# First attention: the key/value modulation group summed on VectorE, and the gated output weights one head step earlier

### Which function is being tuned?

```python
mod = silu(c) @ ada_w[l] + ada_b[l]                  # six vectors of 1024 a layer
h = modulate(x, sh_a, sc_a)                          # x * (1 + scale) + shift
o = fox_attention(q, k, v, logf)                     # layer 0: 16 heads of 64
y = from_heads(o) @ fox_w_o[0]
x = layer_norm(ALPHA * x + (1 + g_a) * y)            # after the first attention
x = layer_norm(ALPHA * x + (1 + g_f) * grouped_moe(modulate(x, sh_f, sc_f)))
kv_sh, kv_sc = split(silu(c) @ kv_ada_w + kv_ada_b)  # the group that the change moves
kv = modulate(x, kv_sh, kv_sc) @ kv_w                # read in layer 1
```

### What does the change do?

Group 3 is made by `share` and `mod_sum` instead of `mod_product`. Its sums go to the tile `h`, its row to a part of `gbc` instead of `mrow`. VectorE does the eight steps of each of the four quarters in pieces: during head steps 2, 3, 4 and 9, after the last head, and, for quarters 2 and 3 whole, after `fold_cols(1)` and the clearing of the tiles. TensorE takes `mod_sum(3)` between the output projections of the two row blocks. The turning of the row into columns and the folding with the norm's weights move into the second pair of experts. `gate_weights` runs in head steps 5, 6, 7 and 8, one half piece each, instead of 5, 6 and twice in 8, and the first halves of the output projection are spread to match.

```diff
-    MROW = {1: 0, 2: 1, 3: 0, 4: 2, 5: 0, 6: 1}
+    MROW = {1: 0, 2: 1, 4: 2, 5: 0, 6: 1}
...
+        hsum = h[:, :, :].rearrange("p b (a n) -> p (b a) n", a=2)
...
-        SUMS = {1: 1, 2: 2, 5: 3, 6: 4}
+        SUMS = {1: 1, 2: 2, 3: 3, 5: 4, 6: 5}
+        def mod_in(gi):
+            return gbc[:, 1, 512:D] if gi == 3 else mrow[:, MROW[gi], :]
...
             def mod_row_out(gi):            # ScalarE
+                if gi == 3:
+                    act.wait_ge(mod_mm, SUMS[3])
+                    act.wait_ge(gr_r, 2)
...
                 for i in range(PAIRS):      # VectorE, experts
+                    if l == 0 and i == 1:
+                        mod_cols(3, 7)
+                        fold_cols(2)
...
                 if p >= 3:                  # VectorE, head steps
                     pair_out(p - 3)
-                if p in (5, 6):
-                    gate_weights(0, 0, p - 5)
-                if p == PAIRS_H:
-                    gate_weights(0, 1, 0)
-                    gate_weights(0, 1, 1)
-            nothing_added()
+                if p in (2, 3):
+                    share(3, 0, range(3 * p - 6, 3 * p - 3))
+                if p == 4:
+                    share(3, 0, (6, 7))
+                    share(3, 1, (0,))
+                if 5 <= p <= PAIRS_H:
+                    gate_weights(0, (p - 5) // 2, (p - 5) % 2)
+                if p == PAIRS_H + 1:
+                    share(3, 1, (1, 2, 3))
+            share(3, 1, (4, 5, 6, 7))
             mod_cols(2, 4)
             gate_row(1, 5)
-            mod_cols(3, 7)
             fold_cols(1)
+            nothing_added()
+            share(3, 2)
+            share(3, 3)
             post_norm(0)
...
             for p in range(PAIRS_H):        # TensorE
-                if p == PAIRS_H - 1:
-                    pe.wait_ge(q_ev, PAIRS_H)
-                    mod_product(3, range(0, 2))
...
-            out_weights(0, 2)
+            out_weights(0, 1)
             out_part(0, 0, 0, range(0, 4))
...
             fox_values(PAIRS_H - 3)
-            mod_product(3, range(2, 4))
+            out_weights(0, 3)
+            out_part(0, 0, 1, range(0, 4))
...
             out_part(0, 1, 0, range(0, 4))
-            mod_product(3, range(4, 6))
             fox_values(PAIRS_H - 1)
-            mod_product(3, range(6, KC))
-            out_weights(0, 4)
-            for b in range(NB):
-                out_part(0, b, 1, range(0, 4))
-            pe.wait_ge(o_ev, PAIRS_H)
+            out_part(0, 1, 1, range(0, 4))
             turn_mod(2, 4)
+            pe.wait_ge(o_ev, PAIRS_H)
             spread_gate(1, 5)
-            turn_mod(3, 7)
-            for b in range(NB):
-                for s_ in range(2):
-                    out_part(0, b, s_, range(4, KC))
+            out_weights(0, 4)
+            for s_ in range(2):
+                out_part(0, 0, s_, range(4, KC))
+            mod_sum(3)
+            for s_ in range(2):
+                out_part(0, 1, s_, range(4, KC))
```

More of the change, by code:

```diff
@@ L744, in mod_row_out @@
             def mod_row_out(gi):
+                if gi == 3:
+                    act.wait_ge(mod_mm, SUMS[3])
+                    act.wait_ge(gr_r, 2)
                 for n in N_ADA[gi]:
                     spent(act, n)
-                a.activation(mrow[:, MROW[gi], :], ps[:, mod_bank(gi), :], ACT.Copy).then_inc(mod_row, 1)
+                a.activation(mod_in(gi), ps[:, mod_bank(gi), :], ACT.Copy).then_inc(mod_row, 1)
             def turned(m):
@@ L962, in share @@
                     dve.wait_ge(mod_mm, SUMS[gi - 1])
-                weigh(dve, d, heap, gi, j, acc[:, j, :], ks)
+                weigh(dve, d, heap, gi, j, (hsum if gi == 3 else acc)[:, j, :], ks)
             def mod_rows(gi):
@@ L1393, in experts @@
                 overflow_tables(l)
-                if l == 0:
-                    fold_cols(2)
                 for i in range(PAIRS):
@@ L1562, in mod_sum @@
                     pe.wait_ge(q_ev, PAIRS_H + 5)
+                elif gi == 3:
+                    pe.wait_ge(q_ev, PAIRS_H)
                 for j in quarters:
-                    mm = t.matmul(ps[32 * j:32 * j + 32, mod_bank(gi), :], ones[:, 0:32], acc[:, j, :],
+                    mm = t.matmul(ps[32 * j:32 * j + 32, mod_bank(gi), :], ones[:, 0:32], (hsum if gi == 3 else acc)[:, j, :],
                                   start=True, stop=True)
@@ L1597, in turn_mod @@
                 for kk in range(4):
-                    mm = t.transpose(ps[:, bank, kk * P:(kk + 1) * P], mrow[:, MROW[gi], kk * P:(kk + 1) * P], ident[:, :])
+                    mm = t.transpose(ps[:, bank, kk * P:(kk + 1) * P], mod_in(gi)[:, kk * P:(kk + 1) * P], ident[:, :])
                 mm.then_inc(mt_mm, 1)
@@ L1619, in turn_stream @@
                         pe.wait_ge(xn_r, 4 * norm + 2 * b + s_ + 1)
-                        if norm == 1 and b and s_:
-                            pe.wait_ge(mod_row, 4)
+                        if norm < 2 and b and s_:
+                            pe.wait_ge(mod_row, 3 + norm)
                         for k in range(4 * s_, 4 * s_ + 4):
@@ L1919, in experts @@
                         pe.wait_ge(tab_s, l + 1)
+                    if l == 0 and i == 1:
+                        turn_mod(3, 7)
                     pe.wait_ge(tp_ev, q + 1)
@@ L1933, in experts @@
                         gate_up(i, 0, lambda k: xw[:, 0, k, 0:CAP], 4, range(KC))
+                    if l == 0 and i == 1:
+                        pe.wait_ge(mc_r, 3)
                     overflow(i, 0)
@@ L2040, in _ @@
             out_part(0, 1, 0, range(0, 4))
-            mod_product(3, range(4, 6))
             fox_values(PAIRS_H - 1)
-            mod_product(3, range(6, KC))
+            out_part(0, 1, 1, range(0, 4))
+            turn_mod(2, 4)
+            pe.wait_ge(o_ev, PAIRS_H)
+            spread_gate(1, 5)
             out_weights(0, 4)
-            for b in range(NB):
-                out_part(0, b, 1, range(0, 4))
-            pe.wait_ge(o_ev, PAIRS_H)
-            turn_mod(2, 4)
-            spread_gate(1, 5)
-            turn_mod(3, 7)
-            for b in range(NB):
-                for s_ in range(2):
-                    out_part(0, b, s_, range(4, KC))
+            for s_ in range(2):
[3 more added lines that the diff above has]
+                out_part(0, 1, s_, range(4, KC))
             turn_stream(0)
```

### What did one profiled run look like?

The page is one execution under the profiler, slowest core; times in us unless marked ns, Lnnn a source line. Parts: engine busy times, 40 slices in busy tenths (PEclk is TensorE's granted clock), DMA queues, the critical chain, the costliest instruction groups (busy, mean ns, idle before and its releaser), DMA issues.

```text
span 855.8 us, 11311 instructions
## 1 busy us (share of the span) xinstructions
PE 779.6 (91%) x3800; PEld 375.8 (44%) x3800; DVE 375.5 (44%) x964; ACT 130.5 (15%) x355; POOL 76.7 (9%) x149
## 2 busy tenths in 40 slices
PE   6899999999999899877949999999999988999784
PEld 3584576445333333322316747754533333333231
DVE  2185876546622222222135967755663213222205
ACT  1002143102200000000002103550320010000000
POOL 1000000011200000000004000121220010000000
PEclk9899999999999999988969999999999999999998
DMA  8999995195899899999999899722579988999991
GB/s 350 431 421 433 427 377 235 50 408 231 338 427 427 334 427 426 426 427 427 426 428 423 330 431 421 324 99 77 218 302 427 427 343 371 402 425 425 426 419 70
DMA packets 23412, 304.62 MB, mean 356 GB/s; under 512 B 2720, under 2 KB 3232, under 8 KB 5280
## 3 DMA queue, kind: packets, MB, share of 16 engines
q1 hardware_dynamic: 22752, 303.14, 84.9%
q10 hardware_dynamic: 576, 0.40, 0.1%
HBM read 302.49 MB, written 1.05 MB: 355 GB/s over the span
## 4 chain that ended last, share of the span: by engine, by line
PE 73%; DMA 16%; DVE 6%; ACT 2%; issue 1%; POOL 1%; DVEq 0%; POOLq 0%; ACTq 0%
PE ps L1844 12%; DMA ring<-in_moe_w_up_dram 9%; PE ps L1646 7%; PE ps L1675 7%; PE ps L1659 6%; PE ps L1852 6%; PE ps L1759 6%; PE ps L1866 5%; PE ps L1857 4%; DMA spare<-in_moe_w_up_dram 4%; DMA ring<-in_ada_w_dram 3%; PE ps L1550 2%; PE ps L1876 2%; PE ps L1827 2%; PE ps L1571 1%
## 5 line engine op out<-in xcount | busy, mean ns | idle before, releaser
L1844 PE MATMUL ps<-ring,hT 128*64 128x512 f32 x288 | 133.9, 620 | 13.9 <-DMA spare<-in_moe_w_up_dram 9.1
L1845 PE MATMUL ps<-ring,hT 128*64 128x512 f32 x224 | 101.8, 607 | 0.0
L1348 DVE TENSOR_TENSOR arena<-arena,ps 128x256 f32<-128x256 f32 (+1 forms) x32 | 11.9, 372 | 191.2 <-ACT arena L858 111.4
L432 DVE SCALAR_TENSOR_TENSOR spare<-ring,csig,spare 128x512 f32<-128x512 f32 x112 | 84.2, 752 | 3.8
L1844 PEld LDWEIGHTS ps<-ring,hT 128*64 128x64 f32 x288 | 39.9, 143 | 99.3 <-issue 99.3
L1857 PE MATMUL ps<-arena 128*128 128x512 f32 x144 | 66.5, 605 | 3.2 <-DVE arena L1357 3.2
L1646 PE MATMUL ps<-hT,ring 128*128 128x256 f32 x256 | 58.4, 392 | 1.5 <-ACT hT L730 1.5
L1852 PE MATMUL ps<-ring,arena 128*64 128x512 f32 x128 | 58.4, 598 | 0.2 <-DVE arena L1350 0.2
L1853 PE MATMUL ps<-ring,arena 128*64 128x512 f32 x128 | 58.4, 598 | 0.0
L1659 PE MATMUL ps<-ring,hT 128*128 128x512 f32 x128 | 55.9, 595 | 0.0
L1646 PEld LDWEIGHTS ps<-hT,ring 128*128 128x128 f32 x256 | 50.4, 198 | 8.9 <-ACT hT L730 1.6
(11 more groups left out here) (310 smaller groups left out, 1052.2 us busy)
## 6 DMA issues: line engine op xcount, KB each, us to landing
ring<-in_moe_w_gate_dram SPq DMA_DIRECT2D x26, 2048.0 KB, 17.1
ring<-in_moe_w_up_dram SPq DMA_DIRECT2D x26, 2048.0 KB, 15.8
ring<-in_ada_w_dram SPq DMA_DIRECT2D x24, 2048.0 KB, 14.6
ring<-in_moe_w_down_dram SPq DMA_DIRECT2D x24, 2048.0 KB, 13.4
ring<-in_fox_w_in_dram SPq DMA_DIRECT2D x6, 2048.0 KB, 20.3
spare<-in_moe_w_up_dram SPq DMA_DIRECT2D x6, 2048.0 KB, 16.0
stream<-in_moe_w_gate_dram SPq DMA_DIRECT2D x6, 2048.0 KB, 18.5
ring<-in_kv_ada_w_dram SPq DMA_DIRECT2D x4, 2048.0 KB, 14.5
```

The costliest lines, as they stand in the source:

```text
L432: ins = alu.scalar_tensor_tensor(out=dst, in0=w[:, k, :], scalar=csig[:, k:k + 1], in1=dst, op0=ALU.mult, op1=ALU.add)
L1844: t.matmul(ps[0:CAP, bank, :], lhs(k), wcols(ng)[:, k, :], start=(k == 0), stop=(k == KC - 1))
L1845: mm = t.matmul(ps[CAP:P, bank, :], lhs(k), wcols(nu)[:, k, :], start=(k == 0), stop=(k == KC - 1))
```

### What were the times without the change?

| | |
|---|---|
| median of three runs | 857.95 us (856.23 to 858.1) |
| the profiled execution | 857.49 us, span 855.8 us |
| TensorE matmul busy | 779.6 us, 91% |
| VectorE busy | 375.5 us, 44% |
| DMA, main queue | 303.14 MB, 84.9% of 16 engines |
| mean granted TensorE clock | 0.974 |
| chain that ended last, by engine | PE 73%, DMA 16%, DVE 6% |
| TensorE ones-matmuls of group 2 (`mod_sum`) | at 117.97 us, 1.06 us |
| VectorE's last copy of a head pair, then the clearing of three tiles | at 165.30 us; 165.73 to 167.85 us |
| last output projection matmul ends | 190.5 us |

### What was expected?

TensorE was taken to bound the kernel up to the output projection's end at 190.5 us; 2.4 us of lateness plus 3.0 of clock made 5.4 us, with at most 0.4 in the experts: 863.3 us, between 859.8 and 866.5.

### Faster or slower?

New time over old: 1.0110, so slower.

| | before | changed |
|---|---|---|
| median of four runs | 857.8 us (856.23 to 858.1) | 866.68 us (865.17 to 869.18) |
| ratio | 1 | 1.0110, 95% interval 1.0094 to 1.0126 |
| profiled execution, span | 857.49, 855.8 us | 865.17, 863.5 us |
| TensorE / VectorE busy | 779.6 / 375.5 us | 777.1 / 397.6 us |
| mean granted clock | 0.974 | 0.971 |

The kernel became 8.9 us slower. TensorE's work shrank by 2.5 us and VectorE's grew by 22 us. The profiled execution is the fastest of the four of the changed kernel, so its trace shows 7.7 us of the 8.9.

What follows compares the result with a forecast made beforehand.

Steps and rivals of the forecast that it cites:

- TensorE loses the product of the key/value modulation, 7.4 us, and gets the addition for 1.06: Last turn of the first attention: 32 matmuls in four bursts, 7.4 us, go; four ones-matmuls, 1.06 us, come.
- it therefore reaches the turn of the second modulation group into columns near 166.6 us: Ahead of the output projection's second half: TensorE reaches the second group's turn near 166.6 us, not at 174.0.
- The sums are complete near 185.0, and TensorE stands idle for about 9 us: After output projection row block 0, done near 175.7 us: TensorE waits about 9 us for VectorE's sums, complete near 185.0.
- 4.65: VectorE before the last two quarters: 4.65 us, the old spacing from TensorE's turn to the last folded column.
- 2.4 us late by the wait alone: End of the output projection: after the wait, ones-matmuls 1.0 and half the projection 6.9 end at 192.9, not 190.5 us.
- The clock costs 3 us more: After TensorE's idle stretch in the output projection: six slow microseconds at half clock do three of work, 3 us more.
- The third group's turn adds at most 0.4 us inside the experts, and the weight stream gives nothing back: Second expert pair: the turn adds at most 0.4 us; expert loads move with stream readiness and freed slots, recovering nothing.
- The rival that the expert stage has its weights earlier and swallows the delay: Expert stage, DMA-fed: three product slots freed sooner bring its weights earlier and absorb the delay, 858 us.

### Why was the prediction wrong by a little, with the right cause?

The main cause of the measured 8.9 us (866.68 against 857.8, ratio 1.0110) is that two whole quarters of the new sums, 16 steps of VectorE work and 11.9 us, stand between the gate row and the norm, where VectorE had been waiting for TensorE (5.1 us ahead of the norm). TensorE needs the sums in the middle of the output projection and stood still for 9.69 us. With these two quarters summed on GpSimd, and everything else of the change kept, the kernel took 858.66 us beside 858.77 for the kernel before, and the idle time ahead of the addition was gone. With six of the eight steps of both quarters left out, the gather of the experts' rows, the first matmuls behind the norm and the routing, came 4.57 us earlier than in the kernel before instead of 6.60 us later. (The whole of that kernel took 867.97 us, because its other keys and values cost layer 1 one more overflow round; only its trace up to the gather bears on this.) This cause accounts for 6.6 us at the gather; about 2 of the 8.9 us lie behind it and are only in part explained.

The prediction said 863.3 us, between 859.8 and 866.5, and slower with a chance of 0.84. The direction and the mechanism held; the time came out 0.2 us above the range. Two steps failed: the removed product was taken off TensorE's time in full, though its first burst had filled a wait, and nothing was put down for what happens behind the first layer's experts. Point by point (times from a trace of the changed kernel are given as they stand, or less 0.75 us, by which its start was later):

- *TensorE loses the product of the key/value modulation, 7.4 us, and gets the addition for 1.06.* The instructions are as said. The step that failed is the next one, that it therefore reaches the turn of the second modulation group into columns near 166.6 us. It came there at 169.13 us, 168.4 with the later start taken off. The prediction subtracted all four bursts in full, but the first had filled a wait for the softmax of the seventh head step. Without it the trace shows 1.25 us of idle time there, and the six transposes behind it took 1.21 us instead of 0.88. So of the 7.4 us 5.6 came. With only the gate weights moved and the product kept, that wait isn't there, and the kernel took 857.37 us beside 857.16.
- *The sums are complete near 185.0, and TensorE stands idle for about 9 us.* The idle time was 9.69 us. The sums ended at 187.8 us (187.0 with the later start taken off), 2 us later than said, because VectorE's chain there hangs on the turn that was 1.8 us late; its steps were priced right (11.9 us measured, 11.8 said). The prediction's 166.6 and 4.65 also make 171.25 and not 171.1, too little to matter.
- *2.4 us late by the wait alone.* With TensorE kept busy during the wait, so that the clock stayed up, the gather came 4.88 us late. This is the term that was too small, by 2.5 us. Of these, 2.0 are the late end of the sums, mostly the 1.8 us of the missed step; most of the rest is the 0.25 us from the end of the sums to TensorE's first matmul, and rounding.
- *The clock costs 3 us more.* It fell and came back as said, but it was back about 3.5 us after the restart and not 6 us. The trace of the kernel with the busy TensorE puts the price at 1.7 us (7.96 us for the addition and the projection, against 9.68). This term was too large, by 1.3 us. The 6 us were read from one restart in the trace of the kernel before, at 444.44 us, where it was 5.5 us. The same product restarted in the other traces shows that one reading gives no price: the clock was back after 2.6 us with only the gate weights moved, 4.1 with TensorE kept busy, and 6.0 in the changed kernel. The page "TensorE: Matmul & The Clock Gate" of the Trainium skill says in Part 1 that the number of slow matmuls at a kernel's start changes from run to run; these restarts, in mid-kernel, spread in the same way (2.6 to 6.0 us).
- *The third group's turn adds at most 0.4 us inside the experts, and the weight stream gives nothing back.* A weight load that was issued at 256.09 us before is issued at 263.85 after: 7.01 us late, each counted from the issue of the first piece of `kv_ada_w` in its own trace, against 6.60 at the gather. So 0.4 us, and nothing given back; the store at the end is 6.93 us late. The rival that the expert stage has its weights earlier and swallows the delay fell.
- *Behind the first layer's experts nothing was put down.* 6.6 at the gather and 0.4 in the experts are 7.0 us, 864.8 from the 857.8 of the kernel before, which would still be in the range. The profiled pair differs by 7.7, of which 0.75 is the later start. Of the 8.9 us between the medians about 2 are therefore not placed at any wait of the change. The traces show where such time can come from: one overflow round of layer 1's experts took 2.8 us longer in the repeated run of the changed kernel at a lower clock, and 1.5 to 1.7 us longer in three of its variants (with the addition after the projection, with TensorE kept busy, and with two quarters on GpSimd), but no longer in the fastest run of the changed kernel, in the kernel before and with the gate weights moved alone. Whether this is what lifts the median, and why it struck those executions, was not tested and stays open.

Taking TensorE's wait out of the projection repaired the kernel only in part (864.29 us with the addition after the projection, beside 857.16): the norm is behind the same sums in VectorE's queue. The larger fault is the place of the work in VectorE's order, not the place where TensorE asks for it.

### What carries over to other kernels?

Work taken off the busiest engine is worth only what it displaces on the chain: take off the bursts that filled a wait (look for what the next instruction would have waited for), and find the place in the other engine's order where the new work ends, since everything behind it in that queue, here a norm, is late too. An engine that is 44% busy over the span may have no free time in the ten microseconds that count. And a run that leaves out part of the computation must be read up to the point where its values steer the work, here the routing.

### What did the runs show of the hardware?

The same stretch of a kernel can run at either clock. A modulation product at 444 us restarts after an idle stretch of about 10 us, first in the kernel before, where the clock was back after 5.5 us, then with the gate weights moved, where it was back after 2.6:

```profile
444.44 7.21 PE L1550 MATMUL ps<-ring,crep 128*32 128x512 f32 x40 [10.48 <-DMA ring<-in_ada_w_dram]
```

```profile
444.44 5.79 PE L1547 MATMUL ps<-ring,crep 128*32 128x512 f32 x40 [9.80 <-DMA ring<-in_ada_w_dram]
```

The clock also falls where no pause is long, and not in every execution. The same overflow round in layer 1, with pauses of at most 1.01 us, first in the changed kernel, where the clock stays at 1.00 from 680 to 700 us, then in its repeat, where it is 0.91:

```profile
695.81 1.92 PE L1893 MATMUL ps<-spare,fold 128*32 128x512 f32 x16 [1.01 <-DVE fold L1391]
698.55 1.99 PE L1927 MATMUL ps<-arena,fold 64*128 64x512 f32 x8 [0.81 <-DVE arena L1394]
```

```profile
695.42 2.83 PE L1893 MATMUL ps<-spare,fold 128*32 128x512 f32 x16 [1.01 <-DVE fold L1391]
699.04 3.79 PE L1927 MATMUL ps<-arena,fold 64*128 64x512 f32 x8 [0.80 <-DVE arena L1394]
```

The same matmuls took 2.83 and 3.79 us instead of 1.92 and 1.99, 2.7 us more in one round. The kernel before and the one with only the gate weights moved show 1.00 there too, the kernels with the addition after the projection, with the busy TensorE and with the sums on GpSimd 0.91.

GpSimd's work on SBUF, the on-chip memory, slowed VectorE by the kind of its operands (PSUM is the memory of TensorE's accumulators): 637 against 288 ns for a scaling with SBUF on both sides, 1010 against 749 for an operation with two SBUF inputs, and nothing for a copy out of PSUM (549 against 555). The Trainium skill, page "GPSIMD Engine Reference", section 1, Specifications, says that GpSimd's SBUF interfaces are shared with VectorE and contend with instructions that run in a two-port mode or have two SBUF inputs. The steps with two SBUF inputs and the copy out of PSUM agree with it; whether the scaling, which has one SBUF input, ran in a two-port mode no row here shows.
